# Delta mixer: the 16-row chunk's inverse beside the first chunk, norms on row groups, last rows counted three ways

**Trace summary.** How to read it: one execution, slowest core, us unless ns; L and a number is a source line. 1 busy time by engine, 2 the same in 40 slices (tenths; PEclk the granted TensorE clock), 3 DMA queues, 4 the chain that set the end, 5 groups by cost and what they waited for, 6 DMA issues and landing times. The chain is left out here.

```text
span 2340.5 us, 29892 instructions
## 1 busy us (share of the span) xinstructions
PE 2102.5 (90%) x9770; PEld 1280.7 (55%) x9770; DVE 1019.3 (44%) x2405; ACT 722.8 (31%) x1694; POOL 460.4 (20%) x443
## 2 busy tenths in 40 slices
PE   6999899999878886888869999999999978998997
PEld 4554466655677775556633444554554435774343
DVE  1000000182566563899712121107788866662122
ACT  3121000031333333766610011115233336653110
POOL 1000000000233330111111112014377650002211
PEclk9999999999899996899979999999999989998999
DMA  8010112010000002110063466202400002104854
GB/s 278 18 63 30 58 36 72 13 40 1 5 10 6 10 10 78 57 56 19 1 200 125 130 188 218 92 15 65 163 9 18 27 25 87 48 10 160 276 171 163
DMA packets 126702, 178.50 MB, mean 76 GB/s; under 512 B 23672, under 2 KB 95672, under 8 KB 125136
## 3 DMA queue, kind: packets, MB, share of 16 engines
q1 hardware_dynamic: 96312, 130.08, 16.9%
q0 software_dynamic: 11024, 25.89, 3.5%
q10 hardware_dynamic: 19216, 20.69, 2.9%
HBM read 147.08 MB, written 29.61 MB: 75 GB/s over the span
## 5 line engine op out<-in xcount | busy, mean ns | idle before, releaser
L215 PE MATMUL banks<-fr_w,actT 128*128 128x512 f32 (+1 forms) x640 | 227.1, 517 | 0.0
L3648 POOL TENSOR_SCALAR ch_hits_last<-c_chosen_last,ch_cand 40x1024 f32<-40x1024 f32 (+1 forms) x62 | 178.1, 2881 | 119.3 <-DVE ch_cand L3748 76.9
L215 PEld LDWEIGHTS banks<-fr_w,actT 128*128 128x128 f32 x640 | 124.3, 195 | 101.7 <-issue 93.2
L3740 DVE TENSOR_SCALAR_CACHE_REDUCE ch_hits<-c_chosen,ch_cand 128x384 bf16<-128x384 f32 (+1 forms) x186 | 175.9, 946 | 6.6
L596 PE MATMUL banks<-actT 128*128 128x350 f32 (+1 forms) x576 | 170.8, 460 | 6.3 <-ACTq L606 6.3
L2522 PE MATMUL banks<-a_weights,actT 128*128 128x512 f32 x384 | 175.5, 606 | 0.0
L3668 PE MATMUL banks<-ptg_w,actT 128*128 128x512 f32 x384 | 165.0, 592 | 0.0
L596 PEld LDWEIGHTS banks<-actT 128*128 128x128 f32 x576 | 110.1, 191 | 66.6 <-ACTq L606 6.4
L2522 PEld LDWEIGHTS banks<-a_weights,actT 128*128 128x128 f32 x384 | 71.2, 192 | 96.6 <-issue 96.6
L1872 ACT ACTIVATE aa_prob<-aa_prob,aa_mx 128x128 f32<-128x128 f32 (+7 forms) x128 | 98.1, 767 | 82.8 <-DVE aa_mx L1970 68.4
L3668 PEld LDWEIGHTS banks<-ptg_w,actT 128*128 128x128 f32 x384 | 73.0, 190 | 91.6 <-issue 90.9
(11 more groups left out here) (535 smaller groups left out, 3656.5 us busy)
## 6 DMA issues: line engine op xcount, KB each, us to landing
tok_rows<-fr_stage SPq DMA_DIRECT2D x8, 1028.0 KB, 3.9
fr_w<-w_in_e_dram SPq DMA_DIRECT2D x8, 1024.0 KB, 21.8
a_pages<-cache_a_k_dram SPq DMA_DIRECT2D x58, 128.0 KB, 2.8
c_pages<-cache_c_k_dram SPq DMA_DIRECT2D x54, 128.0 KB, 3.9
c_pages<-cache_c_k_dram POOLq DMA_DIRECT2D x49, 128.0 KB, 4.3
actT<-w_in_e_dram SPq DMA_DIRECT2D x6, 1024.0 KB, 5.5
a_weights<-w_out_e_dram SPq DMA_DIRECT2D x3, 2048.0 KB, 12.7
a_pages<-cache_a_v_dram SPq DMA_DIRECT2D x48, 128.0 KB, 3.2
```

Of the source, the lines that this page charges most:

```text
L215: last = nc.tensor.matmul(m.ps[:, j, 0:w_j.shape[-1]], m.actT[:, c, t * P:t * P + P], w_j[:, c, :], start=(c == 0), stop=(c == KC - 1))
L3648: nc.gpsimd.tensor_scalar(hits_last[:, a:b], x_last[0:r_last, a:b], cand[0:r_last, LAST_J:LAST_J + 1].bitcast(F32), None, ALU.is_ge)\
L3740: tile_steps.after(V.tensor_scalar(hits[0:r, 0:x.shape[-1]], x[0:r], cand[0:r, j:j + 1].bitcast(F32), None, ALU.is_ge, ALU.add, accum_out= ...
```

**Timings so far.**

| what | value |
|---|---|
| time, median of 3 runs | 2344.25 us (2339.8 to 2348.32) |
| the profiled execution's own time | 2342.18 us |
| its span in the profile | 2340.5 us |
| busy share of the span | PE 90%, PEld 55%, DVE 44%, ACT 31%, POOL 20% |
| compares of the last rows on GpSimd (L3648) | 62 of 2881 ns mean |
| counts on VectorE (L3740) | 186 of 946 ns mean |
| update of the candidate thresholds (L3748) | 31, first at 1679.1 us, last at 1919.9 us |

**Task.**

```python
act = jax.nn.silu(conv)                                # q, k, v: 4 heads each
q = _l2norm(q) * B_DK ** -0.5                          # x * rsqrt(sum(x*x) + EPS)
k = _l2norm(k)
...
def _gdn_chunk(s0, q, k, v, g, beta):
    gcum = jnp.cumsum(g, axis=-1)
    decay = jnp.where(incl, jnp.exp(gcum_i - gcum_j), 0.0)
    a = jnp.where(strict, beta * decay * kk, 0.0) + eye
    rhs = beta * (v - jnp.exp(gcum) * (k @ s0))
    u = triangular_solve(a, rhs)                       # unit lower
    o = jnp.exp(gcum) * (q @ s0) + (qk * decay) @ u
    s_new = jnp.exp(g_last) * s0 + (k * jnp.exp(g_last - gcum)).T @ u
...
_, idx = lax.top_k(jnp.where(admissible, score, -jnp.inf), k_sel)    # layer 1, k_sel = 256
```

**Modification.** Four things change. The 16-row chunk gets buffers of its own in spare space, semaphores of its own and places in banks 6 and 7; its inverse is worked between the steps of chunk 0, and only its work on the state stays at the end, after that of chunk 7, with the steps of both interleaved. A clearing of semaphores (`recycle()`) is put ahead of the mixer. The norms' roots lie on three groups of partitions (0, 32 and 64), so their reciprocal runs on 72 partitions by 350 columns instead of 8 by 1048, and three matmuls of 8 rows each spread them into three banks, begun six units before the last; the last eight feature units use two banks in turn. In `choose`, the last rows' columns are counted three ways (832 and 832 by GpSimd and ScalarE, the last 392 by VectorE), and the transposes of the keys are split into those of the full tiles and those of the last one. The excerpt leaves out the mixer's many lines that only pick the buffer, bank or semaphore by the chunk; ScalarE, VectorE and GpSimd weave the steps of the 16-row chunk in just as TensorE does.

```diff
     product, copied = m.sem(f"{tag}_product"), m.sem(f"{tag}_copied")
-    bank = lambda u: (u + 4) % (2 * NS)
+    few = 2 * NS * (tiles // 2 - 1) - 2
+    bank = lambda u: (u + 4) % (2 * NS) if u < few else u % 2

...
                 with nc.allow_non_contiguous_dma(reason="a gain vector onto partitions"):
@@ -794,20 +798,21 @@
                 def sums(f):
                     pe.wait_ge(squared, f + 1)
                     if f == 0:
-                        pe.wait_ge(picks_in, 32)
+                        pe.wait_ge(picks_in, 16 * (NS + 1))
                     for k, (t0, tn) in enumerate(SLICES):
                         last = nc.tensor.matmul(m.ps[32 * k:32 * k + NQK, SUMS, 0:tn], pick[:, f, :],
                                                 sq[:, f % 2, t0:t0 + tn], start=(f == 0), stop=(f == NQK - 1))
                     last.then_inc(summed, 1)

-                def widen(j):
-                    t0, tn = SLICES[j % NS]
-                    if j == 0:
+                def widen(f):
+                    if f == 0:
                         pe.wait_ge(inverse, 1)
-                    if j >= 2:
-                        pe.wait_ge(scaled, j - 1)
-                    nc.tensor.matmul(m.ps[:, WIDE[j % 2], 0:tn], spread[:, j // NS, :], root[:, t0:t0 + tn], start=True,
-                                     stop=True).then_inc(widened, 1)
+                    if f >= 2:
+                        pe.wait_ge(scaled, NS * (f - 1))
+                    for k, (t0, tn) in enumerate(SLICES):
+                        last = nc.tensor.matmul(m.ps[:, WIDE[f % 2][k], 0:tn], spread[32 * k:32 * k + NQK, f, :],
+                                                root[32 * k:32 * k + NQK, 0:tn], start=True, stop=True)
+                    last.then_inc(widened, 1)

                 made = 2
                 for f in range(NF):
@@ -819,8 +824,8 @@
                 wide = 0
                 for u in range(made, UNITS):
                     make_unit(pe, u)
-                    for j in range(wide, min(wide + 8, NQK * NS) if u >= UNITS - 3 else wide):
-                        widen(j)
+                    while wide < NQK and NQK * (u + 6 - UNITS + 1) > 6 * wide and u >= UNITS - 6:
+                        widen(wide)
                         wide += 1

             @block.scalar
@@ -847,9 +852,10 @@
...
+        def small(n, width):
+            a = taken[0]
+            taken[0] += 2 * n * HG * width
+            assert taken[0] <= spare.shape[-1]
+            return spare[:, a:taken[0]].rearrange("p (g k h c) -> p g k h c", g=2, k=n, h=HG)
+
         u, o, y = (sb(x, [P, B_H, P]) for x in ("u", "o", "y"))

-        T_, U, pre = D1, N4, G1
...
+        sems = lambda c, g: s_tail[g] if c == FULL else s[g]
+        nth = lambda c: 0 if c == FULL else c
         names = ("gate_in half_set state_stored sums_mm cums_out cums_step exps_out keys_out ws_mm qs_mm qs_out u_out au_mm o_out "
                  "ds_mm state_out oss_out ors_out gated y_out y_mm y_turned")
         z = {x: m.sem("dp_" + x) for x in names.split()}
...
+        lift_at = lambda c: 0 if c == FULL else lifts[c]
+
+        def ps(g, bank, k0, k1, r, c, n=0):
+            if n < FULL:
+                return m.ps[:, 3 * g + bank, :].rearrange("p (k h c) -> p k h c", k=2, h=HG)[0:r, k0:k1, :, 0:c]
+            if bank == Z and c == P:
+                return m.ps[:, 6 + g, :].rearrange("p (k h c) -> p k h c", k=2, h=HG)[0:r, k0:k1]
+            if bank == X and c == P:
+                return m.ps[:, 6 + g, HG * P:].rearrange("p (k h c) -> p k h c", k=1, h=HG)[0:r]
+            a = 2 * HG * TAIL * bank
+            return m.ps[:, 6 + g, a:a + 2 * HG * TAIL].rearrange("p (k h c) -> p k h c", k=2, h=HG)[0:r, k0:k1, :, 0:c]
+
         wide = lambda bank, r, c: m.ps[:, bank, :].rearrange("p (h c) -> p h c", h=B_H)[0:r, :, 0:c]
...
                 def chunk(c, C):
+                    aside = lambda step, *a: step(FULL, TAIL, *a) if c == 0 else None
                     triangles(c, C)
+                    aside(distances)
                     if c:
                         solved(c - 1, P)
                     diagonal(c, C)
+                    aside(triangles)
                     if c:
                         outputs(c - 1, P)
                     powers(c, C)
+                    aside(diagonal)
                     if c:
                         states(c - 1, P)
                     inverse8(c, C)
@@ -1269,28 +1355,40 @@
                     for j in range(len(spans(C))):
                         lift(c, C, j)
                         if j == 0:
-                            if c + 1 < NT:
-                                distances(*CHUNKS[c + 1][::2])
+                            if c + 1 < FULL:
+                                distances(c + 1, P)
+                            aside(powers)
                             if c:
                                 normed(c - 1, P)
+                        if j == 1:
+                            aside(inverse8)
+                    aside(lift, 0)

                 def drain():
-                    for step in (solved, outputs, states, gated, normed):
-                        step(FULL, TAIL)
+                    solved(FULL - 1, P)
+                    outputs(FULL - 1, P)
+                    states(FULL - 1, P)
+                    solved(FULL, TAIL)
+                    gated(FULL - 1, P)
+                    outputs(FULL, TAIL)
+                    states(FULL, TAIL)
+                    normed(FULL - 1, P)
+                    gated(FULL, TAIL)
+                    normed(FULL, TAIL)

                 loop(first, chunk, drain)
...
+                    for g in both:
+                        turn_in(c, C, g)
+
                 def chunk(c, C):
+                    aside = lambda step, *a: step(FULL, TAIL, *a) if c == 0 else None
                     scores(c, C)
+                    aside(turn_tail)
                     if c:
                         on_state(c - 1, P)
                     transposed(c, C)
+                    aside(rows)
                     square(c, C)
+                    aside(scores)
                     if c:
                         within(c - 1, P)
                     quad(c, C)
+                    aside(transposed)
                     if c:
                         to_state(c - 1, P)
                     inverse8(c, C)
+                    aside(square)
                     for j in range(len(spans(C))):
-                        lift(c, C, j)
+                        lift_start(c, C, j)
+                        lift_end(c, C, j)
                         if j == 0:
-                            if c + 1 < NT:
-                                rows(*CHUNKS[c + 1][::2])
+                            if c + 1 < FULL:
+                                rows(c + 1, P)
                             if c:
                                 turn_out(c - 1, P)
+                            aside(quad)
+                        elif j == 1:
+                            aside(inverse8)
+                        elif j == 2:
+                            aside(lift_start, 0)
+                    aside(lift_end, 0)
+                    aside(prepare)
                     prepare(c, C)

                 def drain():
-                    for step in (on_state, within, to_state, turn_out):
-                        step(FULL, TAIL)
+                    on_state(FULL - 1, P)
+                    within(FULL - 1, P)
+                    to_state(FULL - 1, P)
+                    on_state(FULL, TAIL)
+                    within(FULL, TAIL)
+                    to_state(FULL, TAIL)
+                    turn_out(FULL - 1, P)
+                    turn_out(FULL, TAIL)

                 loop(first, chunk, drain)

...
         wmax = max(x.shape[-1] for x, _ in tiles)
         hits, hits_last = sb("hits", [P, wmax], BF16), sb("hits_last", [r_last, w_last], HITS)
-        pieces = [(0, 512 * 2), (512 * 2, w_last)]
-        half_count = sb("half_count", [r_last, len(pieces)])
+        pieces, OWN = [(0, 832), (832, 1664)], 1664
+        part_count = sb("part_count", [r_last, len(pieces) + 1])
         count, need, below, extra = (sb(x, [P, NTL]) for x in ("count", "need", "below", "extra"))
...
+        order = sorted([(at(i), "out", i) for i in range(EARLY_UNITS, ALL)]
                        + [(LOOP_AT + LOOP_US * i, "count", i) for i in range(BITS)])

         with nc.Block() as block:
@@ -3676,8 +3822,10 @@
                                                 start=(c == 0), stop=(c == KC - 1))
                         if c == KC - 1:
                             last.then_inc(s["made"], 1)
+                pe.wait_ge(copied, TOKENS)
+                key_tiles(nc, m, range(FULL), 3).then_inc(s["turned"], 1)
                 pe.wait_ge(copied, ALL)
-                key_tiles(nc, m).then_inc(s["turned"], 1)
+                key_tiles(nc, m, range(FULL, NT), 3).then_inc(s["turned"], 1)

...
```

(134 more changed lines are left out.)

271 lines of the change are left out of this document (151 added, 120 removed).

**Effect.** New time over old: 0.988, so faster.

The changed kernel took 2316.67 us as the median of four runs (2312.05 to 2321.17), against 2344.93 us for the kernel before in the same comparison: a ratio of 0.988, with a 95% interval from 0.9852 to 0.9908. The profiled execution took 2312.29 us, with a span of 2310.6 us, 29.9 us less than in the profile before. The busy shares hardly moved: PE 90%, PEld 55%, DVE 45%, ACT 31%, POOL 19%.

A forecast was written before the change was run, and what follows sets the result against it. The prediction took the kernel as a chain of stages with barriers, each gain read at its stage's end, with TensorE the limit at the norms' end. Norms 13, mixer 4 and selection 12 us make 29 us off: 2315 us, range 2303 to 2328.

The forecast's parts named there:

- The mixer's term: Mixer: 10 us off its last part, less 5 us for chunk 0's woven steps and about 1 us for clearing; net 4 us.
- The norms' term: End of the norms: spreading matmuls side by side on three row groups, about 6 us instead of 20; 13 us off.
- One remark at this term: End of the norms: if the row groups did not overlap, the gain would be about 5 us.
- the price of 5 us for the weave: Mixer's chunk 0: waits and small steps woven in were put at 5 us longer.
- The selection's term: End of the selection: rounds of about 7.5 us instead of 8.0 end before TensorE's last product; 12 us go.

**Why the prediction was right in its sum, and wrong in one term.**

The time was forecast at 2315 us and came out at 2316.67. The sum had three terms: 13 us at the norms, 4 us at the mixer, 12 us at the selection. The traces gave 13.3, 0.3 and 14.7, and 1.5 us behind them. The mixer's term was 3.7 us too large and the selection's 2.7 us too small; that they nearly cancel is luck.

**The main cause** is the shorter ends of two stages, which TensorE's work and a wait of TensorE set, and not the reordered mixer that the change is named after. The first is the spreading of the inverse norms: 48 matmul records of 8 rows took 20.8 us before and take 6.91 us on three row groups (groups of partitions from 0, 32 and 64). With all of them put on one row group they took 19.43 us, the mixer started 12.6 us later, and the kernel took 2331.68 us, a ratio of 0.9933 to before instead of 0.988. The second is the round of the bisection: with GpSimd's two pieces put back to 1024 and 1032 columns, and nothing of the last rows on VectorE, a round took 8.0 us instead of 7.5, the selection 13.1 us more, and the kernel 2334.73 us (0.9946). The split of the keys' transposes, which stayed in that kernel, is worth 1.7 us without the shorter round.

**The norms' term held.** The prediction argued that the three matmuls of a head would run side by side on three row groups, since three products in the selection do so on column groups. They do: at a granted clock of 1.00 six records took 2.02 us on one group and 0.86 on three, 2.3 times less. The Trainium skill, "TensorEngine Tiling (Array Packing)", section "Theoretical Speedup", gives up to four times for a contraction of at most 32 rows; the 2.3 times here stay below that. Over all 48 records it is 19.43 against 6.91 us, 2.8 times, and this includes the clock, which fell to 0.50 on one group. One remark at this term failed: without the overlap the gain was put at about 5 us, and with all the matmuls on one group it was 0.7 us.

**The mixer's term fell.** The prediction took 10 us off the end and charged 5 us for the steps woven into chunk 0 and 1 us for the clearing of semaphores. The end did get 9 us shorter, and the clearing is cheap: from the end of the norms' last instruction to the mixer's first it is 0.8 us instead of 0.3. The failed step is the price of 5 us for the weave, which was put down without a row behind it. Chunk 0, from the setting of the state to chunk 1's first use of its scores, takes 46.4 us instead of 36.8; with the mixer put back it took 36.9, and with only the woven part left out 38.2. So the weave costs 8.2 us and chunk 0 pays 9.6 us in all, as much as the end gives; where the other 1.4 us come from is open. The mixer's change alone, on the kernel before, took 2348.74 us against 2345.49, a ratio of 1.0013 from 0.9999 to 1.0027.

Two places in the changed kernel's timeline show how small steps delay a chunk when they stand in front of its own in an engine's program: ScalarE scales the small chunk's rows ahead of chunk 0's own copies, and TensorE prepares the small chunk's columns ahead of chunk 0's.

```profile
599.79 0.34 ACT L1107 ACTIVATE actT<-banks,dp_ex 16x128 f32<-16x128 f32 x1
...
602.79 0.61 ACT L1119 COPY dp_N_NT<-banks 128x256 f32<-128x256 f32 x2
...
631.06 2.23 PE L1385 MATMUL banks<-actT 16*16 16x128 f32 x16 [0.31 <-DVE actT L1318]
```

Twelve activations of 16 rows take the 3.0 us from 599.79 to 602.79, one every 0.25 us, just like the twelve of 128 rows ahead of them: the small chunk is not small for ScalarE here. The copies that chunk 0 needs next then start 12.4 us after the mixer's first instruction, where they started 9.4 us after it before. At the chunk's end, TensorE spends 2.23 us on the small chunk before chunk 0's last products.

Set beside the kernel with the woven part left out, and counted from the mixer's first instruction, chunk 0 is 3.1 us late at these copies, 3.9 us late at the last 128-row step ahead of TensorE's small products (38.8 us against 35.0), 6.7 us late behind them (42.8 against 36.1), and 8.3 us late at chunk 1's first use of its scores. The last 1.6 us go with the clock: the products of 128 rows at the chunk's end run at a granted clock of 0.73 and then 0.54, and at 1.00 with the woven part left out. First the changed kernel, then the other (columns: stretch, its length, busy us of PE, PEld, DVE, ACT and POOL with instructions, granted clock, DMA share, GB/s):

```profile
633.20:635.75 2.55, 2.55 (x17) 2.54 (x17) 0.00 (x0) 1.08 (x4) 0.00 (x0) 0.73 0.00 0
635.75:638.00 2.25, 2.25 (x13) 2.25 (x13) 0.23 (x1) 0.65 (x2) 0.00 (x0) 0.54 0.00 0
```

```profile
628.58:630.42 1.84, 1.84 (x19) 1.84 (x17) 0.42 (x1) 0.65 (x2) 0.00 (x0) 1.00 0.00 0
```

This is read from two timelines; no run took out one of the steps by itself.

**The selection's term was too small** by nearly 3 us. The prediction shortened the rounds so that they end before TensorE's last product, and took off TensorE's wait for the copies behind them. That mechanism held: the product now sets the end, and the wait of 12.35 us is gone. What was missed is the clock. Behind the wait TensorE worked at a granted clock of 0.50, the level of 1.2 GHz; without it the keys' transposes run at 1.00, the level of 2.4 GHz, and take 2.26 us instead of 4.32, and the attention's first four products, at 0.68, take 0.89 us instead of 1.20. With the longer round put back, and a wait of 11.31 us, the clock was 0.50 again and the transposes took 4.01 us. The wait, 2.06 us and 0.31 us make up the 14.7.

**What to carry to other kernels.**

When several short matmuls of few rows sit on TensorE's path, put their operands on different groups of partitions and their results in different banks: here the groups were worth 12.6 us, and the banks were not tried apart. Work that is moved from a stage's end into an earlier chunk must be priced at that chunk's chain, by the instructions put in front of the ones that the chain waits for, and not by what it saves at the end alone: here 9 us saved were 9.6 us paid. A copy that stands behind a loop in program order takes the loop's end as its own, so shorten the loop until another engine sets the end, and look at that engine's granted clock behind the wait: here it was half, and doubled when the wait went.

**What the runs showed of the hardware.**

**Short contractions and the clock.** With all the spreading on one row group, TensorE was busy, as recorded, for the whole of the 13 us of the second row below, and its granted clock still fell to 0.61 on average (0.50 from 563 us on), after 1.00 in the 29 us of the first row with full units. So here it was not a pause of TensorE that came before the fall, but 8-row matmuls (columns as in the tables of stretches above).

```profile
530.00:559.00 29.00, 29.00 (x103) 18.19 (x97) 2.34 (x1) 7.59 (x12) 0.00 (x0) 1.00 0.00 1
559.00:572.00 13.00, 13.00 (x28) 7.30 (x28) 5.50 (x12) 0.46 (x1) 0.00 (x0) 0.61 0.00 0
```

In the changed kernel, with the matmuls side by side, it fell as well, for a shorter time; there TensorE also waited 1.3 us between them.

```profile
559.00:564.00 5.00, 3.67 (x25) 1.41 (x25) 3.94 (x9) 0.46 (x1) 0.00 (x0) 0.87 0.00 0
564.00:572.00 8.00, 8.00 (x21) 4.68 (x24) 1.38 (x3) 0.30 (x1) 0.00 (x0) 0.65 0.00 0
```

The full unit behind the first 24 records took 7.74 us, in a stretch at a granted clock of 0.65, an average of the levels of 1.2 and 2.4 GHz. Those behind the later, shorter bursts of 12 and 6 records took 4.97 and 4.95 us. So the long burst of 8-row matmuls was paid for twice, by itself and by the unit behind it, and the short ones were not.

**VectorE beside GpSimd.** Two VectorE operations of 128x512 with both inputs in SBUF, and none in TensorE's banks, take 1.28 us together in one kernel and 3.4 to 4 us in the other, and the weave swapped which. Before, those with the identity are slow, with GpSimd's masking beside their first half, and those with the second power are fast:

```profile
613.80 5.56 POOL L1016 TENSOR_TENSOR actT<-dp_N_NT,b_masks 128x1024 f32<-128x1024 f32 x2
...
617.07 3.44 DVE L1185 TENSOR_TENSOR dp_G<-ident,dp_D 128x512 f32<-128x512 f32 x2
...
620.42 1.28 DVE L1198 TENSOR_TENSOR dp_G<-dp_G,dp_N 128x512 f32<-128x512 f32 x2
```

After, it is the other way round, and GpSimd's masking lies beside the slow ones:

```profile
604.80 1.28 DVE L1266 TENSOR_TENSOR dp_G<-ident,dp_D 128x512 f32<-128x512 f32 x2
...
607.12 4.65 POOL L1055 TENSOR_TENSOR actT<-dp_N_NT,b_masks 128x1024 f32<-128x1024 f32 x2
...
608.96 3.97 DVE L1279 TENSOR_TENSOR dp_G<-dp_G,dp_N 128x512 f32<-128x512 f32 x2
```

The Trainium skill, "GPSIMD Engine Reference", section "Key points", says that GpSimd shares its SBUF interfaces with VectorE and contends with operations that have two SBUF inputs; these rows agree, with a price of 2 to 3 us for a pair. With the woven part left out, the masking lay beside the pair with the identity again, which took 3.44 us, and the other pair 1.28. No run took the masking away, so that it is the cause is not shown by itself.
